# Slots freed in another order, the global heads' chain packed, the gate's last units cut in slabs

## The edit

Unit 0 comes in one transfer, not four, and the attention norm's weights are the first transfer of ScalarE's queue; the angle columns are asked after the fourth global step, as 64 rows twice. The global heads' scores stand behind band step 2 (counted from 0), their probabilities are transposed behind steps 3 and 4, and both value products stand behind step 4; out units 0 to 5 stand behind band steps 4, 4, 5, 6, 9 and 12, where four stood behind steps 12 to 15. The table of freed slots follows that order, and the first of the two slots under the probabilities waits for their transposes alone. The band steps' halves of x have a ring of four smaller entries. The scores are negated, so that one reduction gives the negative maximum. The mean of the squared keys is formed ahead of the rotary's cosine part. The gate's products are cut in columns 0 to 511, 512 to 767 and 768 to 1023 of each half; its last four units come as four transfers of 768 columns of each half and then four of the last 256; eight warming products stand ahead of the last norm sum, and the gain of the final norm is taken from GpSimd to VectorE.

```diff
-OUT_EARLY = 4
+OUT_BEHIND = {4: (0, 1), 5: (2,), 6: (3,), 9: (4,), 12: (5,)}
...
-BAND_STEPS = {U_KVB + 0.8: 7, U_OUT - 0.5: 13}
...
+FREED_EARLY = (7, 13)
+
+
+def freed():
+
+    order = []
+    for b in range(XB):
+        own = [("u", q_unit(n)) for n in range(GROUPS * b, GROUPS * (b + 1))]
+        order += [("u", 5 * b), ("x", b)] + own if b < XB - 1 else [("x", b)] + own + [("u", 5 * b)]
+    for k in range(KT):
+        if k % GROUPS == GROUPS - 1:
+            order.append(("u", kv_unit(KT + k)))
+        if k + 1 in FREED_EARLY:
+            order.append(("kv", KT + k + 1))
+        if k == 4:
+            order += [("probs", 0), ("pv", 0)]
+        order += [("u", U_OUT + n) for n in OUT_BEHIND.get(k, ())]
+    return order + [("u", u) for u in range(U_OUT + sum(map(len, OUT_BEHIND.values())), UNITS)]
...
+    turn = {token: n for n, token in enumerate(freed())}
+    last = dict.fromkeys(NEAR) | dict(zip(LATE, [("kv", KT + n) for n in FREED_EARLY] + 3 * [("u", U_OUT - 1)]))
+    last |= dict(zip(LAST, (("probs", 0), ("pv", 0))))
...
+        n = min(last, key=lambda n: (turn.get(last[n], -1), n))
+        assert turn.get(last[n], -1) < turn["u", u]
+        before[u], last[n] = last[n], ("u", u)
...
+BAND_W = 2 * BAND
+BAND_AT = (2 * SEQ, 2 * SEQ + BAND_W, 2 * SEQ + 2 * BAND_W, 0)
+BAND_FREE = (KT - X_RING + 1, KT - 1, KT - 1, KT)
...
+WARM_TAIL = 8
...
+GATE_COLS, B_GATE, SLABS = ((0, COLS), (COLS, 3 * COLS // 2), (3 * COLS // 2, FOLD)), (6, 7, 3), 4
...
-            for i in range(GROUPS):
-                sp.dma_start(raw_of(0)[:, cols(i)], weights[0, :, cols(i)]).then_inc(first_w_in[i], 16)
+            sp.dma_start(raw_of(0), weights[0]).then_inc(first_w_in, 16)
...
+            def load_columns(u, first, end, done):
+                from_, to = (t.rearrange("p (s c) -> p s c", s=2)[:, :, first:end] for t in (weights[u], raw_of(u)))
+                sp.dma_start(to, from_).then_inc(done, 16)
+
+            cut = GATE_COLS[2][0]
+            for n in range(SLABS):
+                u = UNITS - SLABS + n
+                sp.wait_ge(*used(BEFORE[u][1]))
+                load_columns(u, 0, cut, slab_in[n])
+            for n in range(SLABS):
+                load_columns(UNITS - SLABS + n, cut, FOLD, last_in[n])
...
-            pool.wait_ge(h_added, 6)
-            pool.wait_ge(gain_wide, 4)
-            pool.tensor_tensor(y[:, COLS:FOLD], h[:, COLS:FOLD], final_gain[:, COLS:FOLD], ALU.mult).then_inc(f_gained, 1)
...
                 keys_values(KT + k)
                 if k == 2:
                     transpose_ka()
-                if k == 3:
                     for i in range(NA):
                         scores(i)
-                if k == 5:
+                if k == 3:
                     transpose_probs(0)
                     transpose_probs(1)
-                if k == 7:
+                if k == 4:
                     transpose_probs(2)
                     transpose_probs(3)
-                if k == 8:
                     apply_probs(0)
-                if k == 10:
                     apply_probs(1)
-                if k >= KT - OUT_EARLY:
-                    out_unit(k - KT + OUT_EARLY)
-
-
-            out_unit(4)
+                for n in OUT_BEHIND.get(k, ()):
+                    out_unit(n)
+
+
+            out_unit(6)
             transpose_kb()
-            out_unit(5)
             for i in range(NA, NT):
                 scores(i)
-            out_unit(6)
             out_unit(7)
...
+            def gate_part(k, c, start, stop):
+                first, end = GATE_COLS[c]
+                for s in range(2):
+                    last = pe.matmul(bank[rows(s), B_GATE[c], 0:end - first], act_a[:, k, :],
+                                     raw_of(U_GATE + k)[:, s * FOLD + first:s * FOLD + end], start=start, stop=stop)
+                return last
+
+            for k in range(KT - SLABS):
                 if k % (FB // 2) == 0:
                     pe.wait_ge(m_ready, 3 + (k >= FB // 2))
-                unit(U_GATE + k, B_UP, act_a[:, k, :], k == 0, False)
+                pe.wait_ge(slot_in[SLOT[U_GATE + k]], FILL[U_GATE + k])
+                for c in range(3):
+                    last = gate_part(k, c, k == 0, False)
+                last.then_inc(unit_used, 1)
                 if k == FB // 2:
                     norm_sum(N_GATE, 3)
-            for b in (0, 2, 1, 3):
-                pe.wait_ge(last_in[b], 16)
-                last = pe.matmul(bank[rows(b // 2), B_UP[b % 2], :], act_a[:, KT - 1, :], raw_of(UNITS - 1)[:, cols(b)], start=False, stop=True)
-                if b >= 2:
-                    last.then_inc(gate_mm, 1)
-            norm_sum(N_FINAL, 5)
+            for n in range(SLABS):
+                pe.wait_ge(slab_in[n], 16)
+                for c in range(2):
+                    last = gate_part(KT - SLABS + n, c, False, n == SLABS - 1)
+                    if n == SLABS - 1:
+                        last.then_inc(gate_mm, 1)
+            for n in range(SLABS):
+                pe.wait_ge(last_in[n], 16)
+                last = gate_part(KT - SLABS + n, 2, False, n == SLABS - 1)
+            last.then_inc(gate_mm, 1)
+            keep_warm(WARM_TAIL)
+            norm_sum(N_FINAL, 3 + len(GATE_COLS))
...
+            act.dma_start(norm_g[:, 0, :], attn_norm_g).then_inc(consts_in["attn_g"], 16)
...
-            act.dma_start(norm_g[:, 0, :], attn_norm_g).then_inc(consts_in["attn_g"], 16)
...
+            def load_columns_of_angles():
+                for i, angles in enumerate((c_cos, c_sin)):
+                    by_column = bass.AP(tensor=angles.tensor, offset=HD // 2, ap=[[HD, TOK], [1, HD // 2]])
+                    for s in range(2):
+                        act.dma_start(rope_col[rows(s), i, :], by_column).then_inc(consts_in["rope_col"], 16)
...
             exp(0)
             exp(1)
             normalise(0)
-            halves_of(KT + 6)
             normalise(1)
             exp(2)
             exp(3)
-            halves_of(KT + 7)
             normalise(2)
             normalise(3)
             probs_out(0)
-            halves_of(KT + 8)
-            halves_of(KT + 9)
+            halves_of(KT + 5)
             probs_out(2)
-            halves_of(KT + 10)
-            halves_of(KT + 11)
+            halves_of(KT + 6)
             heads_out(0)
-            halves_of(KT + 12)
             heads_out(1)
-            halves_of(KT + 13)
-            halves_of(KT + 14)
-            halves_of(KT + 15)
+            for s in range(KT + 7, 2 * KT):
+                halves_of(s)
...
+            dve.wait_ge(ka_squared, TT * KVH)
+            dve.tensor_scalar(k_ms[:, :], k_sumsq[:, :], 1.0 / HD, EPS, ALU.mult, ALU.add).then_inc(ka_mean, 1)
...
-                    last = dve.tensor_scalar(neg_max[:, i:i + 1], row_max[:, i:i + 1], -SCALE, None, ALU.mult)
-                last.then_inc(neg_done, 1)
+                    dve.tensor_reduce(neg_max[:, i:i + 1], src, axis=AX.X, op=ALU.min).then_inc(neg_done, 1)
...
+            def add_part(c):
+                first, end = GATE_COLS[c]
+                dve.wait_ge(sig_done, c + 1)
+                dve.tensor_tensor(gate[:, first:end], gate[:, first:end], e[:, first:end], ALU.mult).then_inc(gated, 1)
+                dve.wait_ge(gated, c + 1)
+                dve.tensor_tensor(h[:, first:end], h[:, first:end], gate[:, first:end], ALU.add).then_inc(h_added, 1)
+
+            add_part(0)
+            add_part(1)
+            add_part(2)
+            dve.wait_ge(gain_wide, 4)
             for b in range(2):
-                dve.wait_ge(sig_done, b + 1)
-                dve.tensor_tensor(gate[:, cols(b)], gate[:, cols(b)], e[:, cols(b)], ALU.mult).then_inc(gated, 1)
-                dve.wait_ge(gated, b + 1)
-                dve.tensor_tensor(h[:, cols(b)], h[:, cols(b)], gate[:, cols(b)], ALU.add).then_inc(h_added, 1)
-            folded_mean(N_FINAL)
-            dve.wait_ge(gain_wide, 4)
+                dve.wait_ge(h_added, 4 + (1, 3)[b])
+                dve.tensor_tensor(y[:, cols(b)], h[:, cols(b)], final_gain[:, cols(b)], ALU.mult).then_inc(f_gained, 1)
+            dve.wait_ge(norm_mm, N_FINAL + 1)
+            dve.tensor_scalar(ms[:, N_FINAL:N_FINAL + 1], bank[:, B_NORM, 0:1], EPS, None, ALU.add).then_inc(norm_mean, 1)
+            dve.wait_ge(f_gained, 1)
             dve.wait_ge(norm_ready, N_FINAL + 1)
-            dve.scalar_tensor_tensor(gate[:, 0:COLS], h[:, 0:COLS], rstd[:, N_FINAL:N_FINAL + 1], final_gain[:, 0:COLS],
-                                     op0=ALU.mult, op1=ALU.mult).then_inc(out_dve, 1)
+            dve.tensor_scalar(y[:, 0:COLS], y[:, 0:COLS], rstd[:, N_FINAL:N_FINAL + 1], None, ALU.mult).then_inc(out_dve, 1)
```

More of the change, by code:

```diff
@@ L87, in allocate @@
     for b in range(XB):
-        last[b], fills[b] = 5 * b + 0.5, int(b > 0)
+        last[b], fills[b] = ("x", b), int(b > 0)
     for u in range(UNITS):
-        n = min((n for n in last if last[n] < u), key=lambda n: (turn_of(last[n]), n))
```

(86 more changed lines are left out.)

66 lines of the change are left out of this document (26 added, 40 removed).

## The computation

```python
def reference(x, p, ...):            # 512 tokens, D = 2048, float32, DEPTH = 1
    u = rmsnorm(h, attn_norm_g[i])
    proj = u @ w_in[i]               # 8 + 8 query heads, 2 + 2 key and value heads of 128
    qa, ka, va, qb, kb, vb = jnp.split(proj, splits, axis=-1)
    oa = global_axial_attention(qa, ka, va, q_norm_g[i], k_norm_g[i], tabs)   # rms-normed q, k; rotary
    ob = window_sink_attention(qb, kb, vb, rel_bias_table, sink_logits[i])    # |i - j| <= 128, bias, sink
    h = h + jnp.concatenate([oa, ob], axis=-1) @ w_out[i]
    m = rmsnorm(h, mlp_norm_g[i])
    h = h + jnp.square(jax.nn.relu(m @ w_up[i])) @ w_down[i]                  # 4 * D wide
    e = rmsnorm(p[i] @ ple_w[i], ple_norm_g[i])
    gate = jax.nn.sigmoid(rmsnorm(h, gate_norm_g[i]) @ w_gate[i])
    h = h + gate * e
    return rmsnorm(h, final_norm_g)
```

## Baseline

| | |
|---|---|
| time, median of 3 runs | 621.59 us (621.04 to 624.91) |
| the profiled execution's own time | 621.79 us |
| its span on the slowest core (core 2) | 620.0 us; all cores 613.9 to 620.0 |
| TensorE busy | 483.1 us, 78% |
| VectorE, ScalarE, GpSimd busy | 91.4, 91.2, 18.4 us |
| moved by DMA | 201.08 MB, 324 GB/s over the span |
| the chain that ended last | DMA 60%, TensorE 36% |

### Profiler output for the unedited kernel

One profiled execution on the slowest core, in us unless ns is written; L12 is line 12 of the kernel. 1 busy time (PEld: TensorE's weight loads), 2 busy tenths in 40 slices (PEclk: granted clock), 3 DMA queues, 4 the chain that ended last, 5 costly groups with the idle time before them and its releaser, 6 DMA issues.

```text
span 620.0 us, 4966 instructions; the slowest of 8 cores (613.9 to 620.0 us)
## 1 busy us (share of the span) xinstructions
PE 483.1 (78%) x2034; PEld 195.7 (32%) x2034; DVE 91.4 (15%) x192; ACT 91.2 (15%) x219; POOL 18.4 (3%) x26
## 2 busy tenths in 40 slices
PE   6999999999999999966666666675676667676663
PEld 2755737686453333311121111121111112112111
DVE  1333337853411000100000000000000000001002
ACT  2324435662320011000010000010000001001002
POOL 0003011110000000000000000000000000000001
PEclk9888888889988989999999999999999999989998
DMA  8999999966999999999999999999999999999993
GB/s 237 337 346 332 337 345 343 314 185 208 330 345 346 346 348 320 336 350 348 343 345 323 348 344 346 345 337 318 355 347 347 347 329 330 354 344 348 348 310 114
DMA packets 31906, 201.08 MB, mean 324 GB/s; under 512 B 4242, under 2 KB 4952, under 8 KB 8332
## 3 DMA queue, kind: packets, MB, share of 16 engines
q1 hardware_dynamic: 31032, 200.28, 95.4%
q10 hardware_dynamic: 852, 0.49, 0.3%
HBM read 200.22 MB, written 0.54 MB: 324 GB/s over the span
## 4 chain that ended last, share of the span: by engine, by line
DMA 60%; PE 36%; DVE 2%; POOL 0%; ACT 0%; issue 0%; ACTq 0%; POOLq 0%; DVEq 0%
DMA raw<-in_weights 37%; PE bank L437 17%; DMA raw_late<-in_weights 16%; DMA raw_last<-in_weights 5%; PE bank L465 4%; PE bank L468 4%; PE bank L471 4%; DMA norm_g<-in_attn_norm_g 2%; PE bank L449 1%; PE bank L607 1%; PE bank L580 1%; PE bank L679 1%; PE bank L476 1%; PE bank L475 1%; PE bank L591 0%
## 5 line engine op out<-in xcount | busy, mean ns | idle before, releaser
L437 PE MATMUL bank<-raw,act_a 128*64 128x512 f32 x432 | 104.6, 613 | 45.4 <-DMA raw<-in_weights 44.9
L437 PE MATMUL bank<-raw,act_b 128*64 128x512 f32 x424 | 103.5, 619 | 27.3 <-DMA raw<-in_weights 26.6
L437 PEld LDWEIGHTS bank<-raw,act_a 128*64 128x64 f32 x432 | 27.8, 138 | 119.6 <-DMA raw<-in_weights 75.9
L437 PEld LDWEIGHTS bank<-raw,act_b 128*64 128x64 f32 x424 | 28.0, 139 | 95.2 <-issue 50.4
L437 PE MATMUL bank<-raw_late,act_a 128*64 128x512 f32 x152 | 37.1, 609 | 15.5 <-DMA raw_late<-in_weights 15.5
L437 PE MATMUL bank<-raw_late,act_b 128*64 128x512 f32 x152 | 38.2, 634 | 13.0 <-DMA raw_late<-in_weights 12.7
L1188 DVE TENSOR_SCALAR y<-bank,rstd 128x512 f32<-128x512 f32 x4 | 3.0, 750 | 279.8 <-PE bank L437 279.8
L938 ACT ACTIVATE y<-bank,rstd 128x512 f32<-128x512 f32 x4 | 2.8, 688 | 280.9 <-PE bank L437 280.9
L465 PE MATMUL bank<-w_hi,xs 128*128 128x512 f32 x96 | 32.9, 455 | 1.7 <-DVE ka_tok L1062 0.9
L437 PE MATMUL bank<-raw,xt 128*64 128x512 f32 x128 | 31.7, 652 | 0.0
L468 PE MATMUL bank<-w_lo,xs 128*128 128x512 f32 x96 | 30.1, 426 | 0.5 <-DVE w_lo L989 0.5
(11 more groups left out here) (165 smaller groups left out, 305.1 us busy)
## 6 DMA issues: line engine op xcount, KB each, us to landing
raw<-in_weights SPq DMA_DIRECT2D x130, 1024.0 KB, 32.0
raw_late<-in_weights SPq DMA_DIRECT2D x38, 1024.0 KB, 32.5
raw_last<-in_weights SPq DMA_DIRECT2D x16, 1024.0 KB, 32.6
raw<-in_x SPq DMA_DIRECT2D x4, 1024.0 KB, 17.3
raw<-in_weights SPq DMA_DIRECT2D x4, 256.0 KB, 10.1
raw_late<-in_weights SPq DMA_DIRECT2D x4, 256.0 KB, 28.8
bias<-bias_scratch SPq DMA_DIRECT2D x4, 160.0 KB, 6.3
out<-y ACTq DMA_DIRECT2D x2, 128.0 KB, 2.7
```

The costliest lines, as they stand in the source:

```text
L437: last = pe.matmul(bank[rows(b // 2), banks[b % 2], :], act, raw_of(u)[:, cols(b)], start=start, stop=stop)
```

## Forecast, written ahead of the run

The prediction took the weight stream, idle for lack of free slots at 124 to 155 us, as the bound: 621.6 less 9.5 for the hole and 0.5 for the tail gave about 611.5 us, range 607 to 616.

## On the chip

New time over old: 0.9923, so faster.

| | before | the change |
|---|---|---|
| time, median of 6 runs each | 621.41 us | 617.27 us (615.49 to 619.37) |
| ratio to before, 95% interval | | 0.9923 (0.9900 to 0.9946) |
| span of the profiled execution, core by core | 613.9 to 620.0 | 610.5 to 617.6 |
| median span of its eight cores | 618.0 | 612.0 |
| GB/s between 118 and 166 us, mean of the eight cores | 264 | 313 |

A forecast was written before the change was run, and what follows sets the result against it.

The forecast's parts named there:

- what bounds the kernel: Over the whole kernel: the weight stream, about 345 GB/s over most of the span, losing 13.3 us between 124 and 155 us.
- the side: Whole kernel: faster by over 1%, chance 0.86; within 1%, 0.12; slower, 0.02.
- some 4 us of idle should be left: Weight-stream hole at 124 to 155 us: earlier freed slots leave some 4 us idle, 9 to 10 us won.
- the counted frees: In the hole: slots free at about 123, 128, 129, 131, 135, 137, 139 and 141; one every 3 us suffices.
- TensorE also starts about 2 us sooner: Kernel start: norm weights, which land at 12.6, are asked first, so TensorE starts about 2 us sooner.
- the key chain: Global heads' keys: the chain loses the 1.76 us of GpSimd's power for which VectorE stood.
- the tail gives little: After the last wait for weights: 0.5 us won, as eight warming products take 3.7 us, about what that chain took.
- The rival: Packed head chain and early out units only move the hole to 165 to 185 us; 622 us or more; slower: 0.02.

The follow-up runs named there:

- the three with the new order: The change with its start put back (ratio to the kernel before 1.0000), with the identity asked by SyncE ahead of x (0.9979), or with its tail put back (0.9959).

## Afterwards

### Why the prediction was wrong

**The main cause of what was measured.** The weight stream stands idle around 118 to 166 us, while its slots are held by work that TensorE has not done yet; the new order lets go of them between the band steps, so less is lost. On the slowest core the stream of those 48 us rose from 235 to 279 GB/s: against 345, a loss of 48 x 110/345 = 15.3 us became 48 x 66/345 = 9.2 us, 6.1 us won. That the order is the cause, and that its worth depends on how late TensorE is, was shown by giving TensorE more work at full clock. With every transpose of x made twice and a short product behind the band steps, the old order asked for the two slots of the global heads' probabilities at 141.8 to 144.9 us, 10 us later than without (137.6 to 142.4 in the first measurement), and took 626.6 us where it took 616.8 without; the new order took 618.3 beside it. Without that work the old order took 616.2 and the new 616.5 side by side in another batch, a ratio of 1.0009.

**Right: what bounds the kernel, and the side.** The prediction had the gain come from a hole in the weight stream. The hole was there, the two slots of the global heads were asked for 14 us sooner (128.4, not 142.4), and the kernel got faster.

**Wrong: "some 4 us of idle should be left", 9.5 us won in the hole.** This is the term that failed. 9.2 us of stream were still lost on the slowest core and 6.1 won. Counted by the share of time in which the DMA engines stood idle, 12.5 us (48 x 0.26) became 6.2 (48 x 0.13), where 4 were forecast. The step that failed is the idle that was read from the counted frees, not their order. Slots were forecast free at about 123, 128, 129, 131 and so on to 141; units were asked for at 124.0, 128.4, 131.2, 133.6 and so on to 142.6, up to 3 us later, and from 130 us the engines were busy throughout. The idle lay ahead of that: no unit was asked for between 108.5 and 124.0 us (106.2 and 118.8 in the kernel before), and only one between 124.0 and 128.4. The unit of 124.0 waits for the fourth band step, which in the kernel before ended 5.2 us sooner; 3.8 us of the delay are the global heads' scores, which the change puts ahead of it, and TensorE was behind the one before at its start, where the count had it ahead. The engines stood idle for two thirds of 118 to 124 us and a third of 124 to 130, so that the hole moved forward by a slice instead of closing.

**Wrong: "TensorE also starts about 2 us sooner".** On core 2 its first product for the keys came 2.1 us later, at 16.0. The first transfer on ScalarE's queue lands early; the identity, now second, landed at 7.5 to 14.1 us over the eight cores (4.3 to 7.4 when it was first), and the transposes need it. Putting the start back brought the first product to 13.1 to 14.2 us but no time in a batch with a high clock (ratio to the kernel before 1.0000 without the new start). Whether those 2 us cost their length at a low clock was not run.

**Nearly right: the key chain.** The prediction had the global keys' chain lose the 1.76 us of GpSimd's power. From the first scaling of the keys to their product with the power's result it took 6.22 us instead of 7.60, on all eight cores: 1.4 won. The power starts 2.2 us sooner in the chain and runs beside VectorE's cosine product, but takes 2.55 us instead of 1.75. The Trainium skill (SBUF — State Buffer, the part "Reading the diagram") says that GpSimd and a VectorE operation with two SBUF inputs exclude each other for a whole instruction. The trace agrees in part: a power issued 0.18 us into a VectorE product of 1.22 took 0.80 us more. But the next VectorE product with two inputs ran its usual 1.23 us (113.86 to 115.09) within the power's time in the profile (112.71 to 115.26), which a lock for the power's whole time would not allow; a time on GpSimd is rough there.

**Missing: the granted clock.** The sum never asked how fast TensorE ran. At 0.87 between 16 and 100 us it is busy for all 84 of the 84 us and comes late to the band steps. With 0.97 to 1.00 there, in two profiles of different batches, the old order has a mean of 311 GB/s in the hole and the new 324: 4.7 and 2.9 us lost, 1.8 won. There the change took 616.54 us against 616.24, ratio 1.0009 (0.9993 to 1.0026). In the first measurement the kernel before had 0.87 to 0.91 on every core. Of the change's cores, the two at 0.87 set the time of the profiled execution (617.6 and 617.3), and the six at 0.94 and more ended 4 to 7 us earlier. The cores at 0.87 alone won some 2 us (619.0 and 620.0 before). So a part of the measured 4.1 us may be luck with the clock; how much cannot be told, as the other executions have only the clock of their whole span on record.

**Missing: a slower stream behind the hole.** Between 202 and 570 us it moved 341.8 GB/s before and 339.9 after, means of eight cores: 368 x 1.9/341.8 = 2.0 us given back. At full clock it was 341.0 and 339.5, 1.6 us, in two batches, which with the 1.8 won leaves the nothing that was measured. Within one batch the kernel with the new start and tail but the old order had 337.9, and the three with the new order 336.5 to 336.8. The new slot table is not the reason by itself: with TensorE's extra work the same table had 341.3 and the old one 340.9. What the reason is stays open; each figure is of one execution.

**Right: the tail gives little.** 0.5 us were forecast. From the last wait for weights to the end 10.7 us passed, against 10.8 before. The eight warming products took 3.60 us and ended 0.8 us behind the last square, for which the norm sum would otherwise have waited; so they took back most of what the shorter chain won.

**The rival did not come, but it is real.** The prediction's way to the other side was a hole that only moves to 165 to 185 us. Between 166 and 184 us all eight cores moved 343 to 347 GB/s, so it was not there. With TensorE's extra work it was, at 260 to 311 GB/s with the new order.

The sum for core 2: 6.1 won in the hole, 2.2 given back later (342 to 340 GB/s), 0.7 between 16 and 100 us (339 to 336), 0.1 won in the tail: 3.3 us, where its span fell by 2.4 and the medians by 4.1.

### What to carry to other kernels

Where a stream waits for slots, take the time at which each slot comes free from the engine that frees it, with the clock that it was granted there, and ask what a high clock would leave of the hole: a better order of the slots is insurance against a late TensorE, here worth 8 us by the medians when it was some 10 us late and nothing when it was not. Look also at what the new order puts ahead of the first slot that comes free: a full stretch of frees behind it does not help while the queue waits for that one. When one small transfer is put at the head of a queue, look at which one takes its place behind the large ones, and who needs it first. Measure such a change in more than one batch, with the clock beside it, before its ratio is believed.

### What the runs showed of the hardware that was not expected

- The granted clock of the same kernel between 16 and 100 us was 0.87 to 0.91 on every core in one batch and 0.98 to 1.00 in another; the mean over the whole span hides where it is low. The kernel before had means of 0.95 in the first and of 0.93 to 0.94 on six cores in the second, and was quicker in the second: with these six cores at 0.81 from 118 to 202 us it took 614.87 us in its profiled execution, against 621.79.
- Neighbouring cores have it in common: in the first profile of the change cores 0 and 1 had 0.99 and 0.96, cores 2 and 3 both 0.87, cores 4 to 7 0.94 or 0.95 between 16 and 100 us, though their first products stood up to 5.5 us apart.
- A transfer of 64 KB asked second on ScalarE's queue, at 1.2 us, landed between 7.5 and 14.1 us on the eight cores of one execution. Asked at 0.7 us as the first of SyncE's queue, ahead of x, it landed at 2.8 to 3.9. The Trainium skill (DMA: Bandwidth & Descriptors, "Queues, rings and completion order") says that each DMA engine takes whole packets in turn from the queues that have work. How much of the wait was for such turns was not separated.
